# Moving the clearing of the result rows, the gates' order on VectorE and the first projection's tiles in a fused decoder layer

### What is the reference?

```python
mod = silu(c) @ w_ada + b_ada                       # 6 rows of 1024: shift1, scale1, gate1, shift2, scale2, gate2
h = rms_norm(x, g_norm_mix) * (1 + scale1) + shift1
proj = h @ w_in                                     # 1024 x 3072: q, k, v of two attentions
# (A) dilated window attention, 3 groups of 4 heads, q/k norm and partial rotary, groups mixed by softmax denominators
# (B) stick-breaking attention, 4 heads: z = q k * scale; log(1 - sigmoid(z)) summed from the right
g_dil, g_sb = split(sigmoid(h @ w_branch_gate))     # 1024 x 2048
x = x + gate1 * ((g_dil * (o_dil @ w_branch_dil) + g_sb * (o_sb @ w_branch_sb)) @ w_out)
h2 = rms_norm(x, g_norm_ffn) * (1 + scale2) + shift2
# hierarchical MoE: top-1 of 4 groups, top-2 of the group's 8 experts; each expert SwiGLU 1024 -> 512 -> 1024
x = x + gate2 * moe(h2)
```

### What was edited?

It has four parts.

1. `idle_work(n)`: n plain products of `ident` with the 256 columns of `crep`, into PSUM bank 4, which nothing reads. Five stand ahead of the wait for w_ada's piece 5, three ahead of pieces 6 and 7 each, five behind `mod_columns`.
2. The first two projection tiles are computed together: for each chunk the three products of tile 0, then the three of tile 1. The two w_ada pieces that followed tiles 0 and 1 follow both (`ada_more(0)`, `ada_more(1)`); from tile 2 on the loop is as before.
3. The clearing of `y_rows` is one transfer of 4 MB from 128 partitions. Its source is the last 512 columns of `ada_slot`, zeroed when all 24 w_ada pieces are used, behind the last rotary part. VectorE no longer waits for it in `mod_round(2)`, but in `softmax_max(1)`, which writes over the zeros.
4. VectorE finishes gates 7, 8 and 9 later: the last mixing, the first copy and the first softplus come first, then both `out_T`, then gate 7. Each head's loop finishes gates 2h+8 and 2h+9 behind its arguments, where before it finished gate 2h+10 ahead of the next head's copy and gate 2h+11 behind its softplus; in the last head, where none stood, gates 14 and 15 now stand ahead of the merge.

```diff
@@ GpSimd
-            pool.wait_ge(trig_ok, 2)
-            link(pool.memset(grow[64:128, :], 0.0))
-            def clear_rows(i):
-                pool.dma_start(y_rows[4 * SEQ // 8 * i:4 * SEQ // 8 * (i + 1), :].rearrange("(p r) n -> p r n", p=64),
-                               grow[64:128, :].unsqueeze(1).to_broadcast([64, 4 * SEQ // 8 // 64, CH])
-                               ).then_inc(zero_out, 16)
...
-                if m < 4:
-                    clear_rows(2 * m)
-                    clear_rows(2 * m + 1)
...
             pool.wait_ge(ada_used, 3 * KC)
+            link(pool.memset(zeros, 0.0))
+            pool.dma_start(y_rows.rearrange("(p r) n -> p r n", p=P),
+                           zeros.unsqueeze(1).to_broadcast([P, 4 * SEQ // P, CH])).then_inc(zero_out, 16)
@@ TensorE
+            def idle_work(n):
+                for _ in range(n):
+                    pe.matmul(ps[:, 4, 0:32 * KC], ident[:], crep[:].rearrange("p k n -> p (k n)"), start=True, stop=True)
...
             for k in range(KC):
+                if k >= 5:
+                    idle_work(5 if k == 5 else 3)
                 pe.wait_ge(ada_in[k], 16)
                 ada(k, ada_piece(k), k == 0, k == KC - 1)
...
             mod_columns()
+            idle_work(5)
...
-            for u in range(NU):
+            for k in range(KC):
+                pe.wait_ge(hi_ok, k + 1)
+                pe.wait_ge(lo_ok, k + 1)
+                for u in range(2):
+                    a = [w(0)[:, k, u * P:(u + 1) * P] for w in (w_hi, w_lo)]
+                    mm = split_product(ps[:, u, :], a, [h[:, k, :] for h in (h_hi, h_lo)], k)
+                    if k == KC - 1:
+                        mm.then_inc(proj_done, 1)
+            for u in range(2):
+                ada_more(u)
+
+            for u in range(2, NU):
@@ VectorE
                 if r == 2:
-                    dve.wait_ge(zero_out, 16 * 8)
...
                 if s == 0:
                     dve.wait_ge(qk_tr, QK_LAST - QK_FIRST + 1)
                     dve.wait_ge(ada_used, 3 * KC)
+                if s == 1:
+                    dve.wait_ge(zero_out, 16)
...
-                gate_finish(s)
-            gate_finish(8)
+                if s < 2 * NT - 1:
+                    gate_finish(s)
             mix_args(NT - 1)
             mix(NT - 1)
-            out_T(2)
...
             sb_copy(0)
             sb_softplus(0)
-            gate_finish(9)
+            out_T(2)
             out_T(3)
+            gate_finish(2 * NT - 1)
             for h in range(NH):
                 sb_args(h)
+                for f in (8, 9):
+                    gate_finish(2 * h + f)
                 if h < NH - 1:
                     dil_gate(2 * h)
                 if h + 1 < NH:
-                    gate_finish(10 + 2 * h)
                     sb_copy(h + 1)
                     sb_softplus(h + 1)
-                    gate_finish(11 + 2 * h)
                     dil_gate(2 * h + 1)
```

More of the change, by code:

```diff
@@ L172, in hybrid_layer @@
         ada_slot = xnf[:, 0:2048]
+        zeros = xnf[:, 2048 - CH:2048]
         xg = xnf[:, 2048:3072].rearrange("p (b n) -> p b n", b=2)
@@ L650, in store @@
                 ).then_inc(y_out, 16)
-            pool.wait_ge(zero_out, 16 * 8)
+            pool.wait_ge(zero_out, 16)
             store(0, 0)
@@ L718, in split_product, with ada_more @@
                 return mm
-            for u in range(NU):
+            def ada_more(u):
+                if u == 0:
+                    pe.wait_ge(mod_rows, 1)
+                if u == KC:
+                    pe.wait_ge(mod_rows, 2)
+                pe.wait_ge(ada2_in, 16 * (u + 1))
+                ada(u % KC, ada_slot, u % KC == 0, u % KC == KC - 1)
+            pe.wait_ge(whi_ok, 1)
+            pe.wait_ge(wlo_ok, 1)
+            for k in range(KC):
[9 more added lines that the diff above has]
+            for u in range(2, NU):
                 ch, t = divmod(u, NT)
-                if u == 0:
-                    pe.wait_ge(whi_ok, 1)
-                    pe.wait_ge(wlo_ok, 1)
-                elif t == 0 or u == 2:
+                if t == 0 or u == 2:
                     pe.wait_ge(whi_ok, 2 * ch + 2)
@@ L732, in _ @@
                 for k in range(KC):
-                    if u == 0:
-                        pe.wait_ge(hi_ok, k + 1)
-                        pe.wait_ge(lo_ok, k + 1)
                     if ch == C_SB:
@@ L744, in _ @@
                 if u < 2 * KC:
-                    if u == 0:
-                        pe.wait_ge(mod_rows, 1)
-                    if u == KC:
-                        pe.wait_ge(mod_rows, 2)
-                    pe.wait_ge(ada2_in, 16 * (u + 1))
-                    ada(u % KC, ada_slot, u % KC == 0, u % KC == KC - 1)
+                    ada_more(u)
                 if QK_FIRST <= u - 1 <= QK_LAST:
```

### Where does the old version spend its time?

The page is one execution under the profiler, slowest core; times in us unless marked ns, Lnnn a source line. Parts: engine busy times, 40 slices in busy tenths (PEclk is TensorE's granted clock), DMA queues, the critical chain, the costliest instruction groups (busy, mean ns, idle before and its releaser), DMA issues.

```text
span 972.7 us, 11286 instructions
## 1 busy us (share of the span) xinstructions
PE 889.4 (91%) x4193; PEld 513.6 (53%) x4193; DVE 480.5 (49%) x837; ACT 197.5 (20%) x330; POOL 142.0 (15%) x175
## 2 busy tenths in 40 slices
PE   3699889999986999999999999999999998998884
PEld 2266568998865666478654444434443433333331
DVE  2441255627799666643564344433443344243546
ACT  3432123325443233232210000000000000000000
POOL 1000321302341111261200100000000000000110
PEclk9799989999998999999899999999999999999998
DMA  9877876100314020464578999999999999999996
GB/s 345 316 234 253 300 264 220 60 33 6 115 49 142 1 86 1 172 260 173 224 295 355 422 421 421 421 421 420 421 421 421 421 420 423 420 421 423 421 415 247
DMA packets 60189, 275.04 MB, mean 283 GB/s; under 512 B 8868, under 2 KB 21164, under 8 KB 31988
## 3 DMA queue, kind: packets, MB, share of 16 engines
q1 hardware_dynamic: 54772, 264.41, 68.4%
q0 software_dynamic: 4064, 9.19, 2.6%
q10 hardware_dynamic: 1312, 0.87, 0.3%
HBM read 263.71 MB, written 14.70 MB: 286 GB/s over the span
## 4 chain that ended last, share of the span: by engine, by line
PE 60%; SPq 20%; DMA 10%; DVE 6%; issue 3%; ACT 1%; DVEq 0%; POOL 0%; POOLq 0%; ACTq 0%
PE ps L717 23%; SPq L438 15%; PE ps L1078 12%; PE ps L1097 6%; PE ps L1054 4%; DMA arena<-in_w_expert_down 3%; DMA xn<-in_w_ada 3%; SPq L446 3%; PE ps L675 2%; SPq L393 2%; PE ps L901 1%; PE ps L893 1%; DMA arena<-in_w_ada 1%; PE ps L868 1%; PE ps L1064 1%
## 5 line engine op out<-in xcount | busy, mean ns | idle before, releaser
L1078 PE MATMUL ps<-arena,hT 128*64 128x512 f32 x1024 | 228.8, 596 | 5.1 <-DMA arena<-in_w_expert_up 4.4
L1078 PEld LDWEIGHTS ps<-arena,hT 128*64 128x64 f32 x1024 | 70.3, 137 | 146.5 <-issue 132.6
L1097 PE MATMUL ps<-arena,hT 128*64 128x512 f32 x512 | 116.9, 598 | 15.0 <-DMA arena<-in_w_expert_down 14.0
L1955 DVE TENSOR_SCALAR hT<-hT 128x256 f32<-128x256 f32 x32 | 9.4, 293 | 228.5 <-ACT hT L1428 228.5
L717 PE MATMUL ps<-slot_r,xs_r 128*128 128x512 f32 x320 | 107.1, 407 | 0.4 <-issue 0.4
L717 PE MATMUL ps<-xs_r,slot_r 128*128 128x512 f32 x320 | 102.5, 402 | 2.9 <-DVE hT_r L1530 2.9
L717 PE MATMUL ps<-slot_r,hT_r 128*128 128x512 f32 x224 | 88.6, 396 | 0.0
L717 PEld LDWEIGHTS ps<-slot_r,xs_r 128*128 128x128 f32 x320 | 78.0, 264 | 10.8 <-ACT arena L1288 2.5
L1097 PEld LDWEIGHTS ps<-arena,hT 128*64 128x64 f32 x512 | 34.1, 136 | 76.9 <-issue 57.9
L717 PEld LDWEIGHTS ps<-xs_r,slot_r 128*128 128x128 f32 x320 | 59.0, 190 | 19.4 <-issue 6.1
L641 POOL COPY idx<-small 128x1 int32 (+1 forms) x32 | 6.8, 212 | 409.5 <-DVE hT L1977 391.5
(11 more groups left out here) (291 smaller groups left out, 1079.2 us busy)
## 6 DMA issues: line engine op xcount, KB each, us to landing
arena<-in_w_expert_gate SPq DMA_DIRECT2D x64, 1024.0 KB, 24.2
arena<-in_w_expert_up SPq DMA_DIRECT2D x64, 1024.0 KB, 26.7
arena<-in_w_expert_down SPq DMA_DIRECT2D x32, 2048.0 KB, 29.4
xn<-in_w_ada SPq DMA_DIRECT2D x16, 1024.0 KB, 5.0
arena<-in_w_in SPq DMA_DIRECT2D x12, 1024.0 KB, 8.3
arena<-in_w_ada SPq DMA_DIRECT2D x8, 1024.0 KB, 14.2
arena<-in_w_branch_gate SPq DMA_DIRECT2D x4, 2048.0 KB, 8.2
xs<-in_x SPq DMA_DIRECT2D x8, 512.0 KB, 8.5
```

Source lines behind the costliest of these rows:

```text
L1078: mm = pe.matmul(ps[64 * h:64 * h + 64, 2, :], xeT[:, xb, k, CAP * j:CAP * (j + 1)], w_gu(b)[:, :, k, 256 * h:256 * h + 256], start=(k == ...
L1097: mm = pe.matmul(ps[64 * h:64 * h + 64, 4, :], hhT[:, f % 2, 64 * (f // 2):64 * (f // 2) + 64], w_dn(b)[:, f, h * CH:(h + 1) * CH], start= ...
```

### How long did it take before?

| | before |
|---|---|
| median of three runs | 975.9 us (972.07 to 976.53) |
| the profiled execution | 974.79 us |
| its span, from first to last instruction | 972.7 us |
| mean granted TensorE clock | 0.975 of 2.4 GHz |
| TensorE matmul busy | 889.4 us (91%) |
| VectorE busy | 480.5 us (49%) |
| ScalarE busy | 197.5 us (20%) |
| GpSimd busy | 142.0 us (15%) |
| moved by DMA | 275.04 MB, mean 283 GB/s |
| the chain that ended last | PE 60%, SP's queue 20%, DMA 10%, DVE 6% |

### What did the forecast say?

TensorE's waits before 405 us were taken to decide, the full-DMA expert stream merely shifting along. -1.4 + 4.9 - 8.0 - 11.1 = -15.6 from 974.79 gave 959.2, forecast 960.3 as run median; own range 957.5 to 963, 8-in-10 range 954.5 to 967.5.

### Faster or slower?

The edit saved 1.7% of the run time.

The changed kernel took 958.35 us, median of four runs (957.0 to 959.68); the kernel before took 974.88 us beside it (four runs, 972.07 to 976.53). The ratio is 0.9833, with a 95% interval of 0.9802 to 0.9864. The profiled execution has a span of 955.2 us against 972.7, and a mean granted clock of 0.989 against 0.975. The forecast was 960.3.

The account below looks back on a forecast made before the run.

Parts of the forecast that it names:

- The three places: TensorE standing still before 405 us: w_ada pieces at 28 to 40, a 12.19 us load from 112.23, 8.00 us at 308.3.
- k=7 ends 0.95 us earlier: At w_ada's last early piece: warm products end it 0.95 us earlier, towards a first product at 39.2 instead of 40.63.
- The 59.8 forecast for tile 2: After the paired tiles: tile 2 stands at 59.8 where it stood at 56.4, 3.5 us later, parts 1 and 2 together.
- the two gates moved away: Gates 7 and 8 ahead of the last mixing: without them it starts at 297.1 and ends at 300.8 instead of 307.8.
- The warm gap: Rival at part 2's gap: the clock stays high, 2.1 us less loss, 958.2 us; chance 0.14.
- The worse chain: Rival: second w_ada load takes 6.7 us and bias transfers still hold ScalarE, 1.7 + 1.0, 963.0 us; chance 0.14.
- catch softplus: Rival at the first softplus: POOL blocks L1738 until 314.8, 6.8 us of part 4 lost, 967.1 us; chance 0.11.
- 45 or more: Rival: the 4 MB clear, landing 45 us or more after issue, delays VectorE and the scores; 1003 us; chance 0.04.

Follow-up runs that it names:

- b_wait: Kernel before plus one wait: GpSimd's low parts of weight block 9 wait for the end of the first softplus; ratio 0.9924 (0.9898 to 0.9950).
- g_only: Kernel before with only the new order of the gates; ratio 0.9869 (0.9827 to 0.9910).
- one_early: Kernel before with its eight 0.5 MB clears as one 4 MB transfer from 64 partitions at the first one's place; ratio 1.0008 (0.9980 to 1.0036).
- lag2: Changed kernel with one w_ada piece behind the first tile pair, each further piece and its later users one tile later; 950.74 us, ratio 0.9772.
- lag2_no7: lag2 without the three fillers ahead of w_ada's last piece; ratio 0.9793 (0.9753 to 0.9833).
- lag2_tail: lag2 with only the five fillers behind the modulation columns, none ahead of the pieces; ratio 0.9774 (0.9731 to 0.9818).

### Why was the prediction right, and where it was not?

- **What bounds the kernel.** Right. The three places were where the time lay, and the stretch behind the merge is the same within 3 us in all kernels. They were not the only places: in every profile TensorE stands 2.65 us once more, before at 274.8 to 277.5 (the last section shows why), which neither the forecast nor the change touches.
- **Part 1, fillers, gain 1.4 forecast.** Measured: 0.2 at the first product. The step "k=7 ends 0.95 us earlier" failed: the piece itself took 1.07 us, as forecast, but it landed 1.1 us later, and it does so wherever fillers stand ahead of a piece. What the forecast left out is what the fillers are good for here: with them the pair starts warm, 1.73 us (12.91 less 11.18). The forecast took the pair as warm in any case. So the fillers are worth 1.95 us at tile 2 with the pair, and about nothing without it.
- **Part 2, pairing, loss 4.9 forecast.** Right: from the first product to tile 3 are 27.4 us (67.82 - 40.42) where they were 22.6, 4.8 more. Link by link: the pair 11.18 (11.4 forecast), the load 4.54 (5.0), the cold piece 1.93 (1.93), the cold tile 2 lost 2.0 where 1.2 was taken. The 59.8 forecast for tile 2 counts that loss into its start; measured the same way it is 61.1 (59.17 + 2.0), 1.3 later, nearly all of it part 1's.
- **Part 3, zeros, 8.0 forecast.** Measured 8.5 in the changed kernel, 8.7 alone; the means of the five kernels with eight early clears and of the three with a late one differ by 9. Landing forecast by 211, was 202.6: the 4 MB took 14.8 us, inside the 11 to 17 worked out, and were issued at 187.8 where 193.7 was taken.
- **Part 4, gates, 11.1 forecast.** Measured 10.9 and, alone, 11.7. The suffix products start 7.5 us earlier on tile 12's clock (8.0 forecast), 4.62 us long instead of 6.76; the mask addition is held for 4.57 us; gate 11 waits 0.32 us instead of 0.9. But the account of what had cost the time was thin: the forecast began its sum at the two gates moved away from the head of the stage. b_wait leaves them all in place and gets 7.8 of the 11.7. Beyond the 4.2 us of L1738, GpSimd's second piece held the gate's addition for 4.3 us more (4.72 less 0.42), and that had held out_T. The forecast named both rows, and did not say that they alone might be most of the gain. The other 3.9 fall to the order; no run had both edits, so that this split is a difference, not a measurement.
- **The sum.** -15.6 forecast, -17.5 in the profiles, -16.5 in the medians. The terms were off by +1.2 (part 1), -0.1 (part 2), -0.5 (part 3), +0.2 (part 4). Outside them lie -2.3 between tiles 3 and 9, two short waits that not every profile of a kernel with before's start shows (g_only had only the first), and -0.4 behind the merge. So the good sum owes something to chance.
- **Rivals.** The warm gap is out (0.65 behind it). The worse chain is out (4.54 us, and ScalarE's bias transfers took 1.73 us to issue, not 5.61). GpSimd did not catch softplus: it started 1.9 us behind its end (304.43 against 302.55), as worked out (1.8). The clear landed 14.8 us after its issue, not 45 or more.

In "SBUF — State Buffer", section "SBUF: two separate sides", the Trainium skill has GpSimd and VectorE take a shared port pair for a whole instruction. By that rule, the rows above agree: the held operation ends within 0.5 us of the end of one of GpSimd's two pieces, and the PSUM-fed L1755 (1.49 us at 307.25, beside GpSimd) is not held. The Trainium skill also says there that the one that starts first has the pair. The trace agrees, as far as it goes: in the changed kernel L1757 had started 0.16 us ahead of GpSimd's second piece and took 0.60 us, and that piece took 4.90 us where the first took 4.53. In b_wait and with part 4 the awaited operation had ended before GpSimd started.

### What carries over to other kernels?

A stall behind an operation that reads SBUF beside a long GpSimd operation can be mended at GpSimd: one wait that lets the critical operation go first was worth 0.76% here (0.50 to 1.02), and the new order of the gates, without that wait, 1.31% (0.90 to 1.73). When a loop's first two steps are merged, count the buffers that were refilled between them: keep one step between two uses of a single buffer, and move every later user of what now comes a step later, on all engines. A transfer that nobody waits for should stand where no awaited load meets it; joining it at its old place changed nothing (one_early, 1.0008).

### What did the runs show of the hardware that was not expected?

- A single 128x512 VectorE operation with one SBUF input and a scalar (L1694, addition) is held beside GpSimd as one with two SBUF inputs is: 4.72 us in the kernel before, 0.42 in b_wait. The reciprocal of the same size is not: in the kernel before one starts at 383.02, 0.30 us behind GpSimd's operation of 4.70 us, and takes its 3.35 us.
- The size of the held operation does not matter. In every one of the fourteen profiles a negation of 128 x 4 maxima (0.17 us elsewhere) takes 3.52 or 3.53 us beside GpSimd's low part, ScalarE's exponentials wait for it, and TensorE stands 2.65 to 2.67 us. The timeline of lag2:

```profile
257.54 4.61 POOL L584 TENSOR_TENSOR slot_r<-arena,slot_r 128x2048 fp32r<-128x2048 f32 x1 [3.57 <-ACT slot_r L1252]
258.65 3.53 DVE L1642 TENSOR_SCALAR stats<-stats 128x4 f32<-128x4 f32 x1
...
265.32 1.09 PE L813 MATMUL ps<-ident,xn 128*128 128x128 f32 x8 [2.65 <-ACT xn L1324]
```

  None of the kernels here cures it. By these rows a wait at GpSimd there, as in b_wait, would be worth up to 2.65 us (an estimate; not tried).
- Products that touch no transfer come with a later load. With fillers ahead of the w_ada pieces, the last piece took 14.45 to 14.85 us from its issue to the landing (seven profiles, 14.60 in lag2), without them 13.50 to 13.56 (seven profiles). It is not the clock: b_wait, without fillers, happened to be warm at its last pieces, and the piece came after 13.5 all the same. The traces show one thing that goes with it in all fourteen: a single transfer of 16 KB of the kind "instruction", on a queue of its own, that takes 1.02 to 1.09 us. In the seven with fillers ahead of the pieces it starts between 31.91 and 32.55, while the last piece is on its way; in the seven without, between 34.78 and 35.65, when the piece has landed. The transfers of lag2 in 31:34 have it (kind, packets, MB, share of the 16 engines):

```profile
q8 instruction: 1, 0.02, 2.1%
```

  and lag2_tail, whose fillers stand behind the pieces, has none there, but in 34:37:

```profile
q8 instruction: 1, 0.02, 2.3%
```

  So it is likely that the fillers make TensorE's program longer, that the next part of the program is then fetched earlier, and that this fetch gets in the way of the awaited load, which lands 0.9 to 1.3 us later. That is argued and not shown: no run moved the fetch by itself.
- A gap of the same length costs the clock in one execution and not in another. In lag2 TensorE stood 2.65 us ahead of 265.32, in lag2_no7 2.67 us ahead of 266.82, at the same place of the program (it is the gap of the second item). The table by stretch behind it, first of lag2:

```profile
270.00:280.00 10.00, 8.40 (x51) 7.13 (x50) 9.28 (x18) 3.58 (x11) 4.10 (x2) 1.00 0.35 121
```

and of lag2_no7:

```profile
272.00:282.00 10.00, 10.00 (x40) 8.36 (x40) 9.28 (x18) 3.02 (x10) 3.52 (x2) 0.69 0.05 14
```

The granted clock is 1.00 in the one and 0.69 in the other, and 2.9 us are lost (201.4 against 198.5 in the table). It is not the edit: b_wait, whose one edit comes later in GpSimd's program than this place, and the kernel before part there too. First b_wait, then the kernel before, behind gaps of 2.65 and 2.67 us:

```profile
277.00:287.00 10.00, 10.00 (x40) 8.15 (x39) 9.35 (x16) 4.36 (x10) 4.79 (x2) 0.52 0.05 14
278.00:288.00 10.00, 9.26 (x56) 7.39 (x53) 9.38 (x15) 4.12 (x9) 5.06 (x2) 1.00 0.05 14
```

In b_wait the first stick-breaking products start 2.7 us later for it, counted from tile 12 (166.7 us against 163.9), and its first softplus does not: it stands on VectorE's own chain there. So two profiles of one kernel can differ by nearly 3 us at this place for the clock alone, where TensorE sets the pace.
